# A key tile between values and queries, a later request for the other systems, and own columns loaded a second time

**Trace summary.** One profiled execution on the slowest core, in us unless ns is written; L12 is line 12 of the kernel. 1 busy time (PEld: TensorE's weight loads), 2 busy tenths in 40 slices (PEclk: granted clock), 3 DMA queues, 4 the chain that ended last, 5 costly groups with the idle time before them and its releaser, 6 DMA issues. The chain is left out here.

```text
span 889.5 us, 13936 instructions; the slowest of 8 cores (876.8 to 889.5 us)
## 1 busy us (share of the span) xinstructions
PE 809.6 (91%) x5493; PEld 728.5 (82%) x5493; DVE 456.5 (51%) x824; ACT 313.9 (35%) x493; POOL 266.5 (30%) x249
## 2 busy tenths in 40 slices
PE   4989999999959998858999987999999999999998
PEld 3878888788848776756777776778989999999998
DVE  6589985787762332764999914555442111110003
ACT  7548764443334212824445432312030221110012
POOL 5320121323412532006999804778400000000000
PEclk9999988888869998979999999999999999999999
DMA  8312332343334237988221273875127777777771
GB/s 239 82 48 56 92 87 65 74 77 90 89 89 132 79 87 183 267 263 223 87 87 64 74 181 89 214 175 135 43 69 218 228 198 229 221 230 224 228 219 51
DMA packets 81811, 124.31 MB, mean 140 GB/s; under 512 B 34198, under 2 KB 54633, under 8 KB 81371
## 3 DMA queue, kind: packets, MB, share of 16 engines
q1 hardware_dynamic: 72211, 95.19, 39.8%
q10 hardware_dynamic: 9536, 28.23, 10.9%
HBM read 105.68 MB, written 15.97 MB: 137 GB/s over the span
## 5 line engine op out<-in xcount | busy, mean ns | idle before, releaser
L891 DVE SCALAR_TENSOR_TENSOR w_shared<-wd_acc,ct_taps,w_shared 128x171 f32<-128x171 f32 x288 | 118.3, 479 | 5.0 <-ACT w_shared L694 4.0
L637 PE MATMUL psum<-u_hi,wa_hi 128*128 128x352 f32 (+1 forms) x408 | 103.7, 365 | 11.3 <-DVE wa_lo L261 11.3
L637 PEld LDWEIGHTS psum<-u_hi,wa_hi 128*128 128x128 f32 (+1 forms) x408 | 69.0, 197 | 34.8 <-issue 28.5
L637 PE MATMUL psum<-u_lo,wa_hi 128*128 128x352 f32 (+1 forms) x408 | 91.9, 336 | 0.0
L637 PE MATMUL psum<-u_hi,wa_lo 128*128 128x352 f32 (+1 forms) x408 | 91.8, 335 | 0.0
L637 PEld LDWEIGHTS psum<-u_lo,wa_hi 128*128 128x128 f32 (+1 forms) x408 | 71.9, 196 | 1.6
L637 PEld LDWEIGHTS psum<-u_hi,wa_lo 128*128 128x128 f32 (+1 forms) x408 | 72.0, 196 | 1.5
L1052 POOL TENSOR_TENSOR wd_system<-wd_decay,ct_strict 57x456 f32<-57x456 f32 x21 | 25.1, 1195 | 154.6 <-ACT wd_decay L734 80.9
L1091 POOL TENSOR_TENSOR sv_rest<-sv_rest,sv_work 120x210 f32<-120x210 f32 (+43 forms) x56 | 48.8, 872 | 4.4
L1091 DVE TENSOR_TENSOR sv_mats<-sv_mats,sv_work 128x55 f32<-128x55 f32 (+27 forms) x55 | 48.7, 885 | 1.9
L1088 DVE TENSOR_TENSOR sv_work<-sv_mats 128x55 f32<-128x55 f32 (+27 forms) x55 | 48.3, 879 | 1.4
(11 more groups left out here) (283 smaller groups left out, 1566.7 us busy)
## 6 DMA issues: line engine op xcount, KB each, us to landing
w_shared<-in_weights SPq DMA_DIRECT2D x65, 512.0 KB, 4.6
w_stage<-in_weights SPq DMA_DIRECT2D x30, 512.0 KB, 4.7
w_stage<-in_weights ACTq DMA_DIRECT2D x21, 512.0 KB, 3.9
w_shared<-in_weights ACTq DMA_DIRECT2D x19, 512.0 KB, 4.3
wb_tiles<-in_weights SPq DMA_DIRECT2D x14, 512.0 KB, 4.5
dl_v<-dn_v SPq DMA_DIRECT2D x21, 256.0 KB, 4.5
dl_k<-dn_k ACTq DMA_DIRECT2D x34, 128.0 KB, 3.2
wd_kT<-in_x SPq DMA_DIRECT2D x8, 528.0 KB, 6.9
```

The costliest lines, as they stand in the source:

```text
L637: ins = e.matmul(acc_bank(t, b)[0:m, 0:SPAN], w[:, k, :], xs[:, k, b * SPAN:(b + 1) * SPAN], start=(k == 0 and n == 0), stop=(k == KT - 1 ...
L891: ins = e.scalar_tensor_tensor(own, acc_slot(t, sl, o) if is_query(t) else acc_of(sl, o), ct["taps"][:, conv_no(t), sl, PAD + o:PAD + o + ...
```

**Starting point.**

| what | value |
|---|---|
| time, median of 3 runs | 892.31 us (892.16 to 895.39) |
| the profiled execution: time, span of its slowest core | 891.28 us, 889.5 us |
| span of the eight cores | 876.8 to 889.5 us |
| busy: PE, DVE, ACT, POOL | 809.6, 456.5, 313.9, 266.5 us |
| PE busy in 100:200, 200:320, 320:400 us | 96.47, 105.87, 62.52 us |
| DMA in 320:400 us | 210 GB/s |
| requests for the rest systems | 3 of 507.7 KB, and 507.7 KB for `sv_rest` |

**Reference program.**

```python
def encoder_layer(h, pe, ...):
    u = rms_norm(h, norm_mix)
    proj = u @ w_in
    dn_qkv, dn_z, dn_b, dn_a, at_q, at_k, at_v, gate_dn, gate_at = split_cols(proj, IN_SPLITS)
    qkv = jax.nn.silu(centred_depthwise_conv(dn_qkv, dn_conv_w))
    dq, dk_, dv_ = split_cols(qkv, ...)          # l2_norm of dq and dk_
    o_fwd = gated_delta_chunked(dq, dk_, dv_, g[:, :, 0], beta[:, :, 0])
    o_bwd = flip(gated_delta_chunked(flip(dq), ...))
    y_dn = (rms_norm(o_fwd + o_bwd, dn_out_norm) * jax.nn.silu(dn_z)) @ w_dn_branch
    y_at = block_attention(rope(rms_norm(at_q, q_norm)), rope(rms_norm(at_k, k_norm)), at_v) @ w_attn_branch
    h = h + (jax.nn.sigmoid(gate_dn) * y_dn + jax.nn.sigmoid(gate_at) * y_at) @ w_o
    h = h + jnp.square(jax.nn.relu(rms_norm(h, norm_mlp) @ w_up)) @ w_down
    return h + jax.nn.sigmoid(rms_norm(h, norm_ple) @ w_ple_gate) * (pe @ w_ple)
```

**Modification.** One attention key tile moves from behind the queries to between the values and the queries. The queries' weights get other buffers and other times of request, their products other banks, and pieces of the last value tiles and of two chunks move with them. In the head GpSimd no longer scales the own columns as x arrives; these columns are loaded once more into `u_own` and scaled there later, after the gates' tile. In the second stage the request for the rest systems moves from ahead of weight tile 9 to ahead of tile 15, and the mask for the keys is loaded later, in three rows instead of 65.

```diff
-TILES_A = [("ab", 0)] + [("k", j) for j in range(QKH)] + [("v", j) for j in range(VH)] + [("q", j) for j in range(QKH)] + [("ak", j) for j in range(AKV)] + [("av", j) for j in range(AKV)]
+TILES_A = [("ab", 0)] + [("k", j) for j in range(QKH)] + [("v", j) for j in range(VH)] + [("ak", 0)] + [("q", j) for j in range(QKH)] + [("ak", 1)] + [("av", j) for j in range(AKV)]
...
-Q_AT = 1 + QKH + VH + QKH
+Q_AT = 1 + QKH + VH + 1 + QKH
+BEFORE_Q = Q_AT - QKH - 1
...
-    return Q_AT + (i - n_first + 1) // 2 if i < n_all else Q_AT + 2 + (i - n_all) // 3
+    return (BEFORE_Q + (i - n_first) // 2 * (Q_AT - BEFORE_Q)) if i < n_all else Q_AT + 1 + (i - n_all) // 3
...
-                put(KT * {QKH + VH - 1: Q_AT - QKH + 1, QKH + VH: Q_AT}.get(t, t + 2) + 1 + 2 * c, "turn", t, c)
+                put(KT * (t + 2) + 1 + 2 * c, "turn", t, c)
...
-        return (ring.stage[:, 1, :], r[:, 0:D_MODEL], ring.stage[:, 0, :], sq[:, 0:D_MODEL])[q]
+        return (r[:, 0:D_MODEL], sq[:, 0:D_MODEL], s[1][:, 0:D_MODEL], acc[:, 0:D_MODEL])[q]
...
-                        e.wait_ge(S.hd_own, k - XS + 1)
...
+                e.dma_start(u_own[:, :, :], io["x"].rearrange("k p w -> p k w")[:, :, 0:WIN]).then_inc(S.hd_own, 16)
...
                 e.wait_ge(S.hd_gains, 16)
+                e.wait_ge(S.wd_ab, 1)
+                e.wait_ge(S.hd_own, 16)
                 for k in range(KT):
-                    e.wait_ge(x_landed[k % XS], 16 * (k // XS) + 16)
-                    e.tensor_scalar(u_own[:, k, :], x_in[k % XS][:, 0:WIN], ct["gains"][:, G_MIX + k:G_MIX + k + 1], None, ALU.mult).then_inc(S.hd_own, 1)
-                e.wait_ge(S.wd_ab, 1)
-                e.wait_ge(S.hd_own, KT)
+                    e.tensor_scalar(u_own[:, k, :], u_own[:, k, :], ct["gains"][:, G_MIX + k:G_MIX + k + 1], None, ALU.mult).then_inc(S.hd_own_gained, 1)
+                e.wait_ge(S.hd_own_gained, KT)
                 e.tensor_tensor(u_own[:, :, :], u_own[:, :, :], rstd[:, 0:WIN].unsqueeze(1).to_broadcast([P, KT, WIN]), ALU.mult).then_inc(S.hd_own_done, 1)
...
-                e.dma_start(mask_in[:, :], io["c_keymask"][0].partition_broadcast(MASK_ROWS)).then_inc(stream.mask_landed, 16)
...
                 for J in range(len(stream.early), N_OWN + stream.slots):
-                    if J == 9:
+                    if J == 15:
                         solver.load_rest(e, d_n, io["c_unit"])
                         stored.own_chunks(e)
                     if J == 14:
                         e.dma_start(p_in[:, :, :], io["p"].rearrange("k p t -> p k t")).then_inc(stream.p_landed, 16)
+                        e.wait_ge(S.ow_mask_blank, 1)
+                        e.dma_start(mask_in[0:MASK_ROWS:32, :], io["c_keymask"][0].partition_broadcast(3)).then_inc(stream.mask_landed, 16)
                     stream.load(e, J)
```

More of the change, by code:

```diff
@@ L343, in wide_pieces @@
     for c in range(2):
-        put(KT * Q_AT + 6 + c, "qones", 0, c)
+        put(KT * Q_AT + 2 + c, "qones", 0, c)
     for i, n in enumerate(ORDER):
@@ L356 @@
 SLOTS_A = max(PIECES_A) // KT + 1
-EARLY_AT = {Q_AT: (0, 3), Q_AT + 1: (1, 2), NA - 2: (4,), NA - 1: (5, 6)}
+EARLY_AT = {Q_AT: (0, 1, 2, 3), NA - 2: (4,), NA - 1: (5, 6)}
 N_TURNS = sum(piece[0] == "turn" for piece in AUX_A)
@@ L390, in phase_wide @@
     d_k, d_v, d_n, d_aqk, d_qd = dst
-    S = core.named("hd_const", "hd_gains", "hd_eps", "hd_high", "hd_low", "hd_squared", "hd_added", "hd_own", "hd_summed", "hd_logged", "hd_rooted", "hd_own_done",
+    S = core.named("hd_const", "hd_gains", "hd_eps", "hd_high", "hd_low", "hd_squared", "hd_added", "hd_own", "hd_summed", "hd_logged", "hd_rooted", "hd_own_gained", "hd_own_done",
                    "wd_tapped", "wd_ab", "wd_aux_full", "wd_centred", "wd_taps", "wd_activated", "wd_squared", "wd_rooted", "wd_ready",
@@ L401, in phase_wide @@
     split_no = lambda t: t - sum(is_query(i) for i in range(t))
-    q_bank = lambda t: core.ps[(3, 4, 5, 0)[TILES_A[t][1]]]
-    q_landed = core.sems("wd_q_landed")
+    q_bank = lambda t: core.ps[TILES_A[t][1]]
+    q_landed = core.sems("wd_q_landed", QKH - 1)
+    next_split = {t: t + 1 for t in range(1, BEFORE_Q)} | {BEFORE_Q + 1: BEFORE_Q + 1, Q_AT: BEFORE_Q + 2, Q_AT + 1: BEFORE_Q + 3}
+    next_load = {t: t + 2 for t in range(2, BEFORE_Q + 1)} | {BEFORE_Q + 2: BEFORE_Q + 3}
     conv_no = lambda t: TILES_A[t][1] + {"q": 0, "k": QKH, "v": 2 * QKH}[kind_of(t)]
@@ L451, in acc_empty @@
         elif TILES_A[t][1] in (0, QKH - 1):
-            acc_taken(e, t - 2 if TILES_A[t][1] == 0 else Q_AT - QKH - 1)
+            acc_taken(e, BEFORE_Q if TILES_A[t][1] else BEFORE_Q - 1)
     def product_done(e, t):
@@ L460, in query_place @@
     def query_place(q):
-        return (ring.stage[:, 1, :], r[:, 0:D_MODEL], ring.stage[:, 0, :], sq[:, 0:D_MODEL])[q]
+        return (r[:, 0:D_MODEL], sq[:, 0:D_MODEL], s[1][:, 0:D_MODEL], acc[:, 0:D_MODEL])[q]
     def load_query(e, q):
-        if q % 2 == 0:
-            e.wait_ge(ring.split[(q // 2 + 1) % 2], (Q_AT - QKH - 2 + q // 2) // 2 + 1)
+        if q == 0:
+            e.wait_ge(S.wd_ready, QKH)
         elif q == 1:
-            e.wait_ge(S.wd_ready, QKH)
-        else:
-            aux_is_full(e, AUX_A["ones", QKH, 2])
-        e.dma_start(query_place(q), core.io["weights"][Q_AT - QKH + q]).then_inc(q_landed[q // 2], 16)
+            aux_is_full(e, AUX_A["ones", QKH, 2])
+        elif q == 2:
+            aux_is_full(e, AUX_A["turn", BEFORE_Q - 2, TURNS - 1])
+        else:
+            e.wait_ge(S.wd_tapped, convs.index(BEFORE_Q - 1) + 1)
+        e.dma_start(query_place(q), core.io["weights"][BEFORE_Q + 1 + q]).then_inc(q_landed[max(0, q - 1)], 16)
     def query_weights(e, t):
         q = TILES_A[t][1]
-        e.wait_ge(q_landed[q // 2], 32)
+        e.wait_ge(q_landed[max(0, q - 1)], 32 if q < 2 else 16)
         return query_place(q).rearrange("p (k c) -> p k c", k=KT)
@@ L573, in small @@
                         w = Q_ALL // 2
-                        ins = e.matmul(bank[:, 0:w], ct["ones"][:, :], s[1][:, c * w:(c + 1) * w], start=True, stop=True)
+                        ins = e.matmul(bank[:, 0:w], ct["ones"][:, :], s[0][:, c * w:(c + 1) * w], start=True, stop=True)
                     elif kind == "turn":
@@ L666, in _ @@
                     acc_empty(e, t)
-                    if t == Q_AT - QKH:
+                    if t == BEFORE_Q + 1:
                         e.wait_ge(S.hd_own_done, 1)
@@ L756, in activate_query @@
                     if j == 0:
-                        aux_is_full(e, AUX_A["turn", Q_AT - QKH - 2, TURNS - 1])
-                    e.activation(s[1][:, j * LEN:(j + 1) * LEN], qT[:, j, 0, :], ACT.Square).then_inc(S.wd_squared, 1)
+                        aux_is_full(e, AUX_A["turn", BEFORE_Q - 1, TURNS - 1])
+                    e.activation(s[0][:, j * LEN:(j + 1) * LEN], qT[:, j, 0, :], ACT.Square).then_inc(S.wd_squared, 1)
                 def activate(t):
@@ L781, in load_early @@
                     if J == 0:
-                        aux_is_full(e, AUX_A["turn", Q_AT - QKH - 1, TURNS - 1])
+                        aux_is_full(e, AUX_A["qones", 0, 1])
                     elif J == 1:
-                        aux_is_full(e, AUX_A["qones", 0, 1])
+                        e.wait_ge(S.wd_q_used, QKH - 1)
                     elif J == 2:
@@ L818, in _ @@
                 for t in range(1, SLOTS_A + 1):
-                    if ring.slots < t + 1 < NA and not is_query(t + 1):
-                        ring.high(e, split_no(t + 1))
+                    if t in next_split and next_split[t] > ring.slots:
+                        ring.high(e, next_split[t])
                     if 1 < t <= NA:
                         front(t - 1)
+                    if is_query(t - 1):
+                        activate_query(t - 1)
                     take(KT * t - 1)
                     take(KT * t)
[L825 to L834, removed]
+                    if t in next_load:
+                        ring.load(e, next_load[t])
+                    if t == BEFORE_Q - 1:
+                        load_query(e, 0)
+                        load_query(e, 1)
                     for k in range(1, 4):
@@ L846, in _ @@
                     take(KT * t + 5)
-                    if kind_of(t - 1) == "q":
-                        activate_query(t - 1)
-                    elif is_conv(t - 1):
+                    if t == BEFORE_Q:
+                        load_query(e, 2)
+                    if is_conv(t - 1) and not is_query(t - 1):
                         activate(t - 1)
-                    if t == Q_AT + 1:
+                    if t == BEFORE_Q:
+                        load_query(e, 3)
+                    if t == Q_AT:
                         root_queries()
@@ L996, in _ @@
                         scaled(t - 1)
-                    if ring.slots <= t + 1 < NA and not is_query(t + 1):
-                        ring.low(e, split_no(t + 1))
+                    if t in next_split:
```

(6 more changed lines are left out.)

**Outcome.** Faster: a run takes 0.78% less time than it did.

The changed kernel takes 886.62 us against 894.67 us for the kernel before in the same runs, a ratio of 0.9922 with a 95% interval from 0.9895 to 0.9949: about 7 us faster, where 16 were forecast. The profiled execution took 885.9 us, with a span of 884.1 us on its slowest core, which is core 2, as in the profile before.

A forecast was written before the change was run, and what follows sets the result against it. The prediction took TensorE to bound the projection stage, with only its waits and clock to be won there. Its sum was 892.3 - 11 (key tile) - 8 (later request) + 3 (later scalings) = 876 us, range 866 to 886.

The forecast's parts named there:

- The key tile covers the wait: Projection stage: a 13 us key tile before the queries covers TensorE's 11.5 us wait on ScalarE; net 11 us gained.
- 2 us of new waits: Projection stage: allowance for four queries in a row, each with taps on VectorE and an activation; 2 us lost.
- Eight microseconds from the later request for the rest systems: Second stage: request moved behind six more weight tiles, against TensorE's 9.9 us wait on a weight tile; 8 us gained.
- Three microseconds lost to the later scalings on GpSimd: Head: eight scalings, about 17 us, now come just before VectorE's selection that waits for them; 3 us charged.
- freeing GpSimd in the head gives nothing: Head: TensorE starts when the first weight is split and hardly waits afterwards, so no gain from freeing GpSimd.
- The strongest way to slower: Scalings delay VectorE 17 us through the first key tiles, busier TensorE gets lower clock: 898 us; slower given 0.06.

**Why the prediction was wrong.**

It forecast 876 us and faster; the kernel got faster, but by 7 us (ratio 0.9922) where 16 were forecast, to 886.6 us. The cause of the gain is the key tile between values and queries, which gives TensorE work while ScalarE and VectorE finish the last value tiles: with the tiles, and the queries' buffers and banks, in their old order and all else as changed, the kernel took 894.85 us, a ratio to the kernel before of 1.0007, and TensorE's wait of 11.6 us for ScalarE among the queries was back.

**The key tile covers the wait: right, with its price mis-sized.** The prediction counted 13 us gained among the queries and 2 us lost to new waits, 11 us net. The stretch from the first to the last query matmul fell from 25.3 to 10.6 us on the mean of the cores, 14.7 us and a little more than counted. But the second key tile uses the banks of the first three queries and has to wait for VectorE's taps of the third: 3.4 us on the slowest core, and TensorE then runs its next 2.9 us at half the clock. With the query products in banks that leave the key tile only the first query to wait for (and the queries' sums of squares three matmul rounds later), the kernel took 879.67 us, 6.8 us less (ratio 0.9846), and the stretch from the last query to the second stage fell from 67.1 to 62.0 us on the mean of the cores. By the run in the old order the order brought 7.6 us instead of 11. So what the prediction called 2 us of new waits took back about 7 of the 14.7, and 5 of them are this key tile's; where the other 2 went no run shows.

**Eight microseconds from the later request for the rest systems (ahead of weight tile 15 instead of 9): this step failed.** The prediction took a wait of TensorE in the second stage, 9.9 us for weights, as time that ends with the wait. With the request put back ahead of weight tile 9 the kernel took 885.68 us, ratio 0.9893 (0.9862 to 0.9923), no slower than with the change: the step is worth nothing that shows. The trace before had shown why, in rows that the prediction does not use (start, us, engine, operation; the ends of VectorE and of TensorE in the second stage, then the end of VectorE's solver and the first matmul of the delta rule):

```profile
402.72 0.83 DVE L1091 TENSOR_TENSOR sv_mats<-sv_mats,sv_work 128x640 f32<-128x640 f32 x1
403.06 2.49 PE L1174 MATMUL psum<-u_own,wb_tiles 128*128 128x172 f32 x16
406.36 0.62 PE L1344 MATMUL psum<-ct_ident,av_raw 128*114 128x128 f32 x4 [0.80 <-PEq L1151]
...
513.89 0.26 DVE L1091 TENSOR_TENSOR sv_mats<-sv_mats,sv_work 128x55 f32<-128x55 f32 x1
...
540.64 1.96 PE L1681 MATMUL psum<-dl_ub,dl_k 121*128 121x121 f32 x8 [4.94 <-POOL dl_ub L1649]
```

VectorE ended the second stage at 403.55 us and TensorE at 405.55: no more than 2 us could be had from TensorE there. And past the stage VectorE's solver goes on; the delta rule begins 26.5 us after its last operation, when the inverses have been stored and read back. After the change:

```profile
385.35 0.87 DVE L1251 TENSOR_TENSOR ow_swap_queries<-ow_swap_queries,ow_sin 128x684 f32<-128x684 f32 x1 [8.63 <-DMA ow_swap_queries<-queries]
...
387.79 4.95 PE L1179 MATMUL psum<-u_own,wb_tiles 128*128 128x172 f32 x16 [3.66 <-DMA wb_tiles<-in_weights]
394.42 0.82 DVE L1095 TENSOR_TENSOR sv_mats<-sv_mats,sv_work 128x640 f32<-128x640 f32 x1
395.79 0.62 PE L1350 MATMUL psum<-ct_ident,av_raw 128*114 128x128 f32 x4 [3.05 <-PEq L1155]
...
504.01 0.26 DVE L1095 TENSOR_TENSOR sv_mats<-sv_mats,sv_work 128x55 f32<-128x55 f32 x1
...
534.37 2.03 PE L1687 MATMUL psum<-dl_ub,dl_k 121*128 121x121 f32 x8 [8.67 <-POOL dl_ub L1655]
```

Now VectorE ends the stage, after 8.63 us of waiting for the swapped queries, whose transfers now run beside those that were moved: on core 2 the last four landed 11.1 us after their issue in the median, against 7.0 with the request put back. Second stage and attention together take 196 to 199 us on the mean of the cores in all eight kernels, wherever the request stands; VectorE's last solver operation ends 167 to 169 us after the start of the second stage in each of them, and the delta rule begins 29 to 31 us behind it. The proof is the run with the request one tile later still in which VectorE's last solver steps of the second stage were left to attention: against the same kernel without that edit the second stage fell from 60.0 to 52.9 us, attention rose from 138.5 to 145.1 us, TensorE finished attention 7 us earlier (183.2 instead of 190.3 us after the start of the second stage), and the delta rule began 0.5 us earlier (198.0 instead of 198.5); the kernel took 888.92 us, ratio 0.9923, against 885.83 and 0.9894. VectorE's solver, with its waits and with the store and read-back behind it, is the path through both stages, and TensorE's wait lay beside it.

This path is not VectorE's work alone. In the second stage of the changed kernel VectorE is busy 34.0 of 58.3 us on core 2 and waits 12.9 us for the stored systems and 8.6 us for the swapped queries, while the DMA engines are busy 0.95 of the time. Whether fewer bytes, or these transfers ahead of the weights, would shorten the path no run tested.

**Three microseconds lost to the later scalings on GpSimd: right in kind, about 1.5 in size.** The scalings took 7.38 us, not the 17 us that the prediction took from the head, but VectorE paid for them. GpSimd's and VectorE's rows after the change:

```profile
44.65 7.38 POOL L1039 TENSOR_SCALAR u_own<-u_own,ct_gains 128x176 f32<-128x176 f32 x8 [44.21 <-DVE w_shared L885]
...
46.88 11.54 DVE L895 SCALAR_TENSOR_TENSOR w_shared<-wd_acc,ct_taps,w_shared 128x171 f32<-128x171 f32 x24
```

and before, with VectorE's split of weights ahead of the same taps:

```profile
43.50 4.07 DVE L261 TENSOR_TENSOR wa_lo<-w_stage,wa_hi 128x1024 fp32r<-128x1024 f32 x1
47.50 7.83 DVE L891 SCALAR_TENSOR_TENSOR w_shared<-wd_acc,ct_taps,w_shared 128x171 f32<-128x171 f32 x24
```

The 24 taps took 3.7 us longer, but the split ahead of them, which ran beside GpSimd's multiplication by the norm before, fell from 4.07 to 1.25 us. With the scalings back in the head both are as before (7.83 and 4.06 us). TensorE reaches the second value tile 90.3 and 90.7 us after its first matmul in the two kernels that scale in the head, and 91.8 to 92.6 us after it in the six that scale later, on the mean of the cores: about 1.5 us lost. The time does not show so little: with the scalings back the ratio was 0.9889 (0.9835 to 0.9942) against 0.9922 (0.9895 to 0.9949). That freeing GpSimd in the head gives nothing was right as far as the traces show: the first matmul still waits 10.7 us for the first split weights, 10.9 before (core 2).

**The strongest way to slower** was that the scalings hold VectorE up by the full 17 us and that a busier TensorE is granted a lower clock. The first came to 3.7 us on the taps, as above. The second did not come: the mean granted clock of the eight cores is 0.965 to 0.982 in the profile after, and 0.943 to 0.977 in the one before. The 0.946 of the slowest core there, core 2, and the 0.943 of core 3 are not the rule for the kernel before; in the 22 executions of that kernel that enter the ratios of the experiments the slowest core had 0.958 to 0.969.

**What to carry to other kernels.**

A wait on the busiest engine is worth its length only if no other engine ends the stage soon after: look up the last instruction of every engine at the stage's barrier, and follow the later one on, before a wait is entered in the sum. When short tiles are moved into a row, look at which bank the next long tile needs and who empties it; here another choice of banks was worth nearly as much again as the change (6.8 us by the ratios, 5.1 of them in the stretch that it touches).

**What the runs showed of the hardware.**

**A short stop costs TensorE more than its length.** The stretches before and after the 3.36 us wait at 274.3 us in the changed kernel, then a later one (busy time of each engine, granted clock, share of DMA, GB/s):

```profile
268.00:271.00 3.00, 2.96 (x20) 2.69 (x19) 1.58 (x4) 1.10 (x3) 3.00 (x4) 1.00 0.45 95
274.30:277.20 2.90, 2.88 (x9) 2.54 (x9) 1.18 (x2) 1.94 (x4) 0.00 (x0) 0.50 0.21 43
278.10:281.10 3.00, 3.00 (x19) 2.97 (x19) 0.71 (x2) 2.17 (x4) 0.00 (x0) 1.00 0.00 0
```

Right after the wait the granted clock is 0.50, the 1.2 GHz level, and 9 matmuls are done where 19 are done at 1.00. The Trainium skill, "TensorE: Matmul & The Clock Gate", section "HAM oscillation — how this bites in real kernels", describes a kernel whose TensorE waits for data ahead of each tile, starts every next tile at the low clock and pays for that again at every tile; the trace agrees for this wait, with the 0.50 above. A shorter stop was followed by the same in this trace: after a wait of 1.28 us that ended at 252.0 us (and one of 0.67 us five microseconds earlier) the granted clock was 0.50 from 253.6 to 256.2 us.

**GpSimd beside VectorE.** Of the eight scalings in the head of the kernel before, the quickest took 0.72 us and the middle one 2.49 us, while VectorE ran operations on two tensors; in the changed kernel the eight took 0.79 to 1.41 us each and it was VectorE that slowed, 24 taps in 11.54 us instead of 7.83. In the kernel before, beside one GpSimd multiplication (4.01 us on core 2), an operation of VectorE that took 1.25 us in the changed kernel took 4.07 us, on all eight cores. The Trainium skill, "GPSIMD Engine Reference", section "1. Specifications", lists GpSimd's interfaces to SBUF as shared with VectorE, with contention where VectorE has two SBUF inputs; the trace agrees, by 11.54 against 7.83 us.

**Small transfers pay for large ones on another queue.** ScalarE had issued the four swaps of the last queries, 85.5 KB each, by 372.04 us, and VectorE got them at 385.35 us, 13.3 us later, while SyncE's 2.03 MB of rest systems and its weight tiles were under way. With the request for the rest systems put back ahead of weight tile 9, the same four transfers took 7.0 us from issue to landing in the median, against 11.1 here. The Trainium skill, "DMA: Bandwidth & Descriptors", section "Issuing engines are not separate DMA queues", says that transfers run on the same 16 DMA engines and interleave whichever engine has started them; the trace agrees, with 11.1 against 7.0 us.
